# Attention output of an eight-pair attention stage turned to feature-major by DMA transposes in place of TensorE transposes

### What does this kernel compute?

```python
def mla_band_mixer(h, w_in, g_q, w_uq, g_kv, w_ukv, rel_table, w_out, pos):
    z = h @ w_in                                               # (B, S, AB_IN)
...
    oa = chunk_causal_attention(q, k, kv[..., A_NOPE:]).reshape(bsz, s_len, A_WIDTH)   # 8 heads
...
    ob = chunk_band_attention(bq.reshape(shp), bk.reshape(shp), bv.reshape(shp), rel_table)   # 8 heads
    ob = ob.reshape(bsz, s_len, B_WIDTH)
    y = jnp.concatenate([oa, ob], axis=-1) * jax.nn.silu(gate)
    return y @ w_out
```

### What was edited?

The transposes on TensorE, the copy on VectorE, the use of bank 3 and the three steps of delay are gone. SyncE issues, for each group, four DMA transposes, each of one token tile of both heads (128 tokens by 256 features in, two blocks of 128 features by 128 tokens out), straight from `ytok` into `A3`. Two semaphores, `ld_y`, one for each `ytok` buffer, tell GpSimd that a buffer is free again and TensorE that `A3` is there. The loads of pair `p + 2` now stand in SyncE's program behind the transposes of pair `p`.

```diff
@@
-                        pe.wait_ge(dve_done, ("y", l, 7, t // 4))
+                        pe.wait_ge(ld_y[t // 4 % 2], (l, 7, t // 4))
@@
-                    if turned_at(step) is not None:
-                        p, g = turned_at(step)
-                        pe.wait_ge(pool_done, ("yg", l, p, g, 2))
-                        pe.wait_ge(*banks.put(3, ("ytr", l, p, g)))
-                        tp = bank(3).bitcast(BF16)
-                        for h in range(2):
-                            for qt in range(4):
-                                ins = e.transpose(tp[:, (4 * h + qt) * 128:(4 * h + qt + 1) * 128], ytok(g)[:, qt, h, :], identb[:])
-                        ins.then_inc(mm.h, mm.up(("ytr", l, p, g)))
@@
+                    elif t == 2:
+                        dve.wait_ge(ld_y[0], (l, 7, 2))
+                        dve.wait_ge(ld_y[1], (l, 7, 3))
@@
-                    if turned_at(step) is not None:
-                        p, g = turned_at(step)
-                        key = ("ytr", l, p, g)
-                        dve.wait_ge(mm, key)
-                        e.tensor_copy(A3[:, 2 * p:2 * p + 2, g * 512:(g + 1) * 512],
-                                      bank(3).bitcast(BF16).rearrange("p (h q) -> p h q", q=512)
-                                      ).then_inc(dve_done.h, dve_done.up(("y", l, p, g)))
-                        banks.taken(key, dve_done)
@@
                         if g >= 2:
-                            pool.wait_ge(mm, ("ytr", l, p, g - 2))
+                            pool.wait_ge(ld_y[g % 2], (l, p, g - 2))
                         elif p > 0:
-                            pool.wait_ge(mm, ("ytr", l, p - 1, g + 2))
+                            pool.wait_ge(ld_y[g % 2], (l, p - 1, g + 2))
@@
             def attention(l):
-                for p in range(2, 8):
-                    pair_loads(l, p)
+                for p in range(8):
+                    for g in range(4):
+                        sp.wait_ge(pool_done, ("yg", l, p, g, 2))
+                        sem_ = ld_y[g % 2]
+                        for qt in range(4):
+                            c = g * 512 + qt * 128
+                            e.dma_start_transpose(out=A3[:, 2 * p:2 * p + 2, c:c + 128], in_=ytok(g)[:, qt, :, :]
+                                                  ).then_inc(sem_.h, sem_.up((l, p, g), 16))
+                    if p < 6:
+                        pair_loads(l, p + 2)
@@
-                    sp.wait_ge(mm, ("ytr", l, 7, 3))
+                    sp.wait_ge(mm, ("pair", l, 7))
+                    sp.wait_ge(pool_done, ("yg", l, 7, 3, 2))
                     load_x(l, 2)
```

More of the change, by code:

```diff
@@ L200 @@
 LA = 3
-TURN = 3
 def score_banks():
@@ L233, in closes @@
     return d - 1 if d >= 1 else None
[L236 to L242, removed]
+STEPS = len(ITEMS) + LA
 PAIR_BUF = {0: (32768, 36864, 40960, 45056, 49152, None), 1: (0, 61472, 4096, 65568, 8192, None),
@@ L475, in program @@
         ld_ug = [sema("ld_ug%d" % i) for i in range(2)]
+        ld_y = [sema("ld_y%d" % i) for i in range(2)]
         banks = Banks(tables, semas)
```

### What did one profiled run look like?

The page is one execution under the profiler, slowest core; times in us unless marked ns, Lnnn a source line. Parts: engine busy times, 40 slices in busy tenths (PEclk is TensorE's granted clock), DMA queues, the critical chain, the costliest instruction groups (busy, mean ns, idle before and its releaser), DMA issues.

```text
span 5078.3 us, 66996 instructions; the slowest of 8 cores (4682.8 to 5078.3 us)
## 1 busy us (share of the span) xinstructions
PE 4822.2 (95%) x24638; PEld 2305.5 (45%) x24638; DVE 1852.8 (36%) x3321; ACT 1388.6 (27%) x2701; POOL 512.2 (10%) x765
## 2 busy tenths in 40 slices
PE   0999999999899999999999999999997999999999
PEld 0544443356644444444444534444565444444444
DVE  6542233002545433323455433331126554103543
ACT  0630001136634300001135420011575540001221
POOL 2000000002310000002210000000123000001310
PEclk9878888888778888888899999999999999999999
DMA  9679576133463955553165398763337477423164
GB/s 312 141 149 208 125 173 176 42 101 99 130 143 116 188 142 153 136 113 64 32 156 151 70 201 206 194 184 109 113 107 164 142 180 179 79 54 67 38 170 141
DMA packets 399256, 691.84 MB, mean 136 GB/s; under 512 B 92196, under 2 KB 330052, under 8 KB 355142
## 3 DMA queue, kind: packets, MB, share of 16 engines
q0 software_dynamic: 162000, 272.77, 28.2%
q1 hardware_dynamic: 236936, 414.78, 26.2%
HBM read 666.34 MB, written 159.60 MB: 163 GB/s over the span
## 4 chain that ended last, share of the span: by engine, by line
PE 88%; DMA 5%; DVE 3%; issue 2%; ACT 2%; POOL 0%; DVEq 0%; SPq 0%; ACTq 0%; POOLq 0%
PE PS L784 19%; PE PS L557 15%; PE PS L710 14%; PE PS L580 12%; PE PS L851 9%; PE PS L625 4%; PE PS L752 4%; PE PS L727 3%; PE PS L732 2%; DMA AR<-sg_w_out 1%; PE PS L536 1%; DMA AR<-ab_w_in 1%; DMA A<-w_mod 1%; PE PS L608 1%; ACT AR L1025 1%
## 5 line engine op out<-in xcount | busy, mean ns | idle before, releaser
L784 PE MATMUL PS<-A,AR 128*128 128x512 bf16 x4096 | 982.5, 408 | 0.0
L557 PE MATMUL PS<-AR,A 128*128 128x512 bf16 x4096 | 947.2, 395 | 4.0 <-DMA AR<-sg_w_out 4.0
L710 PE MATMUL PS<-AR,A 128*128 128x512 bf16 x3072 | 735.8, 408 | 6.1 <-DVE AR L1211 6.1
L784 PEld LDWEIGHTS PS<-A,AR 128*128 128x128 bf16 x4096 | 422.2, 103 | 558.5 <-issue 318.2
L557 PEld LDWEIGHTS PS<-AR,A 128*128 128x128 bf16 x4096 | 410.9, 101 | 515.3 <-issue 165.1
L710 PEld LDWEIGHTS PS<-AR,A 128*128 128x128 bf16 x3072 | 317.0, 103 | 426.5 <-issue 245.7
L851 PE MATMUL PS<-AR,A 128*128 128x512 bf16 x2048 | 503.4, 404 | 0.0
L1025 ACT ACTIVATE AR<-PS 128x1024 bf16<-128x1024 f32 (+3 forms) x544 | 435.4, 817 | 227.7 <-PE PS L732 127.8
L580 PE MATMUL PS<-A,AR 128*128 128x512 bf16 x2048 | 492.2, 409 | 2.7 <-DVE AR L1211 2.7
L1185 DVE SCALAR_TENSOR_TENSOR AR<-AR,csF 128x2048 f32<-128x2048 f32 x150 | 351.8, 2345 | 178.2 <-DMA AR<-w_mod 175.8
L1402 DVE TENSOR_TENSOR AR<-PS,AR 128x512 bf16<-128x512 f32 x128 | 88.6, 692 | 703.9 <-ACT AR L1042 703.9
(11 more groups left out here) (120 smaller groups left out, 3487.9 us busy)
## 6 DMA issues: line engine op xcount, KB each, us to landing
AR<-w_mod POOLq DMA_DIRECT2D x96, 1024.0 KB, 9.4
AR<-w_mod SPq DMA_DIRECT2D x64, 1024.0 KB, 6.0
AR<-sg_w_in POOLq DMA_DIRECT2D x24, 2048.0 KB, 26.8
AR<-ab_w_in POOLq DMA_DIRECT2D x22, 2048.0 KB, 22.8
A<-w_mod POOLq DMA_DIRECT2D x32, 1024.0 KB, 20.7
AR<-x SPq DMA_DIRECT2D x32, 1024.0 KB, 8.6
XB<-AR SPq DMA_DIRECT2D x32, 1024.0 KB, 5.9
AR<-XB SPq DMA_DIRECT2D x32, 1024.0 KB, 7.5
```

Source lines behind the costliest of these rows:

```text
L557: ins = e.matmul(bank(b), A3[:, kc, t * 128:(t + 1) * 128], wv[:, kc, :], start=kc == 0, stop=kc == 15)
L710: ins = e.matmul(bank(b), A3[:, kc, t * 128:(t + 1) * 128], wv[:, kc, :], start=kc == 0, stop=kc == 15)
L784: ins = e.matmul(bank(b), wv[:, kc, cb * 128:(cb + 1) * 128], A3[:, kc, tg * 512:(tg + 1) * 512], start=kc == 0, stop=kc == 15)
```

### How long did it take before?

| | |
|---|---|
| median of 3 runs | 4725.22 us (4712.34 to 4906.04) |
| the profiled execution, span of its slowest core (4) | 5078.3 us |
| spans of cores 0 to 3, granted clock 0.989 to 0.995 | 4682.8 to 4720.7 us |
| spans of cores 4 to 7, granted clock 0.905 to 0.911 | 5051.0 to 5078.3 us |
| TensorE busy, whole span of core 4 | 4822.2 us (95%) |
| TensorE busy, core 4 from 1080 to 1440 us (attention of layer 0) | 329.8 of 360 us |
| ScalarE, VectorE, GpSimd busy in the same stretch | 219.9, 129.3, 104.9 us |
| chain that ended last | TensorE 88%, DMA 5%, VectorE 3% |

### What was expected?

The prediction took TensorE to bound the attention stage: 4725 us less 33 us for transposes and their wait, plus 10 us of stalls in banded pairs, gave about 4702 us, 8 times in 10 between 4665 and 4820.

### Faster or slower?

Slower: a run takes 1.0% more time than it did.

The changed kernel takes 4769.14 us (median of 5 runs, 4762.41 the fastest) against 4721.96 us before: a ratio of 1.010, with a 95% interval of 1.0085 to 1.0115. It is slower by about 47 us, where about 23 us of gain were forecast. Now and then an execution has a lower TensorE clock on one die and takes longer; the ratios, and the times of the kernels further on, leave those out.

What follows compares the result with a forecast made beforehand.

Steps and rivals of the forecast that it cites:

- about 23 us of gain: Whole kernel: forecast 4702 us from 4725, with 33 us won and 10 us of new stalls.
- TensorE sets the pace, and taking the transposes from it is worth time: Attention stage: TensorE busy 329.8 of 360 us, ScalarE has room; removing the transposes wins about 33 us together.
- 27 us for 64 groups: Attention, both layers: time won by removing eight transposes per group, some 27 us at the full clock.
- the forecast counted 2.9: End of a layer's attention stage: the one wait of the transposes, 2.9 us, goes too, 6 us in all.
- the dense pairs have room: Dense pairs of attention: said to have more room for the DMA transposes than banded pairs; no size given.
- the last landing isn't waited for: End of attention: the output stage begins with tokens whose transposes are long done, so no wait; no size given.
- stalls of a few us in banded pairs, some 10 us over both layers: Banded pairs: transposes behind the next loads may land 15 us late, against two ytok buffers; about 10 us lost.
- room in the queue: Banded pair, about 33 us: loads take some 16 to 20 us of queue, transposes 5 to 7 more; this fits.
- the way to a slower kernel: Banded pairs: transposes of 2.5 us or more need 40 us against 33; about 4850 us. Slower by over 2%: 0.19.

### Why was the prediction wrong?

**The main cause.** The DMA transposes sit in SyncE's program behind the loads of the next pairs. Those loads hold SyncE for about 11 us per pair, the gate's load alone for 7.0 to 8.9 us, and the first transpose behind them takes 4.1 us to issue. The gated rows have two buffers, so GpSimd waits 9.0 to 12.6 us for a free one, once in each of three banded pairs per layer. In the banded pairs GpSimd also has to blank a corner of the probabilities for TensorE, further back in the same program; TensorE's waits for that `memset` rose from 4.0 to 82.0 us over both layers, 63.3 us of them in six stalls of 8.7 to 12.3 us, each behind one of GpSimd's six. That this is the cause is shown by a kernel with all the work and nothing changed but the order, the loads spread one by one between the groups: it took 0.9988 of the time before (0.9941 to 1.0036), where the changed kernel takes 1.010 (1.0085 to 1.0115). With the change undone in the banded pairs alone, their part of a layer fell from about 149 back to 121 us. The time, 4769 us, still lies inside the range that was forecast, 4665 to 4820 us; that is luck, for it got there by a loss where a gain was forecast.

**Right: TensorE sets the pace, and taking the transposes from it is worth time.** In the dense pairs, where nothing new got in the way, the stage went from 196.7 to 190.7 us a layer, 6 us for 16 groups. That is 0.38 us for a group, near the 0.42 us that 27 us for 64 groups means. With the 9.4 us that the transposes waited (4.7 us a layer on core 0, all in banded pairs, where the forecast counted 2.9), 24 + 9 = 33 us stood to be won by this estimate; 12 us of it, in the dense pairs, were.

**Right: the dense pairs have room, and the last landing isn't waited for.** GpSimd did wait 4.8 to 7.9 us for transposes six times in the dense pairs. No `memset` for TensorE followed closely, and TensorE lost nothing. The output stage waited for no transpose either. What the forecast left out is that the loads for that stage now stand behind the last transposes: SyncE issued its `MROW` rows at 1292 us, where it had issued them at 1222 and 1239 before, VectorE waited 20.4 us for them, and TensorE 4.1 us in turn, in layer 0.

**Wrong, the step that failed: "stalls of a few us in banded pairs, some 10 us over both layers".** The forecast saw the right danger, a group's transposes behind the next loads against two buffers, and mis-sized it: TensorE's six stalls behind it come to 63.3 us, and its idle time in the attention of both layers rose by 48 us on balance (82.5 to 131.0 us), as other waits fell. Three things were missing:

- It priced room in the queue (16 to 20 us of loads, 5 to 7 us of transposes, in a pair of 33 us) and not SyncE's own time. A transpose costs SyncE 1.22 us to issue (the median of 256); a group is ready to be overwritten 6.1 us after its gate product at the best, with groups of about 7 us, so little is left for a delay. The 16 issues of a pair, 11.4 us of load issues and 3 us more for the first transpose are 34 us of SyncE, more than the 31 us that a banded pair lasted. With four buffers in place of two the pairs still went at 32 to 35 us each, which fits that sum; no run shows it alone.
- The price of a load on SyncE could be read before: the gate's load, the last of six, held SyncE for 8.4 to 10.5 us in the kernel before as well, which cost nothing then, since nothing else was waiting in that program. These are its rows, of core 0 in the timeline of before:

```profile
1151.91 0.47 SPq L1823 DMA_DIRECT2D AR<-BK  x1
1152.42 0.56 SPq L1826 DMA_DIRECT2D AR<-BV  x1
1153.02 8.91 SPq L1839 DMA_DIRECT2D AR<-GT  x1
```

- It took a late buffer for GpSimd's trouble. The `memset` that TensorE needs at every banded item is behind the gate product that waits, in the same program, and starts 0.18 us after it. So each wait of GpSimd of 9 to 12.6 us reached TensorE nearly whole (12.57 us on GpSimd and 12.28 us on TensorE in the longest, 9.03 and 8.74 us in the shortest).

**Wrong in form: the way to a slower kernel.** It was given as a transpose that takes 2.5 us or more in its queue, about 4850 us. A transpose takes 1.22 us to issue and lands 2.4 us after its issue began, the next one following at once, so 16 take 20 us and not 40; the delay comes from the same queue, by the loads that stand ahead of the transposes.

**Not foreseen: what waiting does to the clock.** In the banded pairs the granted clock fell from 0.94 and 0.96 to 0.85 and 0.82, and 792 to 795 instructions kept TensorE busy as long as 911 to 913 had before. It is back at 0.96 where the banded pairs have no DMA transposes. In single stretches of 4 us it fell from 1.00 to 0.50 while TensorE stood in a stall of 10.58 us, and was back at 1.00 within 6 us of its resuming. It was low without long stalls too: with the loads spread TensorE's longest wait in layer 0's banded pairs was 3.7 us on the slowest core, and the granted clock there still averaged 0.86. Over the attention of both layers TensorE's busy time fell by 5.5 us (554.5 to 549.0), where the transposes taken out are worth 24 us by the dense pairs. So up to some 18 us of the loss lie in the lower clock, an estimate from these rows; no run isolated it.

**A second, smaller obstacle.** In pair 7 two blocks of output weights, 2 MB each on GpSimd's queue, share the DMA engines with the last transposes. With the loads spread, the transposes there landed in 8.1 us (median); with the weights requested later as well, in 2.7 us, and the banded pairs became shorter by 5.4 us in layer 0 and 3.6 us in layer 2, the mean of the cores. The weights then came 23.7 us late for the output stage, 4776.8 us in all.

What stays open: even with the loads spread the banded pairs take 127 to 135 us, rather more than the 121 to 125 before, though the transposes left TensorE. Gate loads that now come up to 7.7 us late, the waits in pair 7 and a granted clock of 0.86 to 0.88 are seen; no kernel here removed all of them at once without putting another wait in their place, and none issued the transposes from another engine than SyncE.

### What carries over to other kernels?

When work moves from a busy engine to a DMA, price three things apart: the issuing engine's time for each instruction, the time to landing, and what else stands in the issuing engine's program; here 16 short issues and 6 loads overfilled a queue whose bytes had room. Look in the profile of before for issues that take long (a load of 8 to 10 us that costs nothing now is a wall for whatever is put behind it), and spread such loads between the urgent ones. And follow a wait one engine further: an engine with slack that runs in order passes its wait on when something urgent is behind it.

### What did the runs show of the hardware?

- A DMA transpose of 128 tokens by 256 features (64 KB, SBUF to SBUF) takes SyncE 1.15 to 1.22 us to issue and lands 2.3 to 2.4 us after the issue began when nothing is in the way. One after the other that is 64 KB in 1.22 us, 54 GB/s. The Trainium skill's page "Advanced Engine Details and Errata", section "X-Bar Transpose (TRN2)", expects 350 to 400 GB/s; at this size the issue sets the rate, and the measured rate decides.
- Loads of 1 MB take 0.47 us each to issue until about three are under way; the next one held SyncE for 7.0 to 10.5 us. With three of the four cut to 64 KB the last one took 2.8 to 3.7 us.
- With stalls of TensorE of about 10 us every 35 us the granted clock was 0.85 where it had been 0.94, and 0.82 where it had been 0.96, of the full one (2.4 GHz) over the stretch. Around one stall it went from 1.00 to 0.50, the lower level of 1.2 GHz, while TensorE stood 10.58 us, and back to 1.00 within 6 us of its resuming. With the loads spread, the banded pairs of layer 0 had no wait of TensorE over 3.7 us on the slowest core, and the clock still averaged 0.86 there.
